# Ten steps for the reciprocal root, and a last store's first half spread at another block and scaled by two engines

## The edit

The root's eleven instructions after the sum with epsilon become nine: a seed made in one instruction instead of two, one step with its own constants, and one longer step, instead of three equal ones. `STEPS` counts one more, for the instruction that adds epsilon. Every norm and every head uses this function. In the last block of the second network the first half's spread is put ahead of block 14 instead of 19; after it VectorE multiplies feature blocks 0 to 3 of the first half itself, reading the spread from PSUM, and GpSimd multiplies only blocks 4 to 7. SyncE's waits follow.

```diff
-RSQRT_SEED = float(0x5F3759DF)
+RSQRT_SEED = float(0x5F1FFFF9)
+RSQRT_A, RSQRT_B = 0.703952253, 2.38924456
...
-STEPS = 12
+STEPS = 10
...
-            for a, made in enumerate((ya_made, y_made)):
+            for a in range(2):
                 at = slice(a * HALF, (a + 1) * HALF)
                 for d, n in STORES:
-                    sp.wait_ge(made, d + n)
+                    if a == 1:
+                        sp.wait_ge(y_made, d + n)
+                    elif d < KH:
+                        sp.wait_ge(yb_made, d + n)
+                    else:
+                        sp.wait_ge(ya_made, d + n - KH)
...
-                        if a == 1 and f == 19:
+                        if a == 1 and f == 14:
                             spread_half(0)
...
             pool.wait_ge(last_rinv, 1)
-            for d in range(KD):
+            for d in range(KH, KD):
                 pool.wait_ge(gained, d + 1)
                 pool.tensor_tensor(x[:, d, 0:HALF], x[:, d, 0:HALF], rinv[:, 0:HALF], ALU.mult).then_inc(ya_made, 1)
...
-                then(dve.tensor_scalar(ycol[:, c].bitcast(I32), acol[:, c].bitcast(I32), 1, None, ALU.logical_shift_right))
-                then(dve.tensor_scalar(ycol[:, c].bitcast(I32), ycol[:, c].bitcast(I32), -1.0, RSQRT_SEED, ALU.mult, ALU.add))
-                for _ in range(3):
-                    then(dve.scalar_tensor_tensor(tcol[:, c], ycol[:, c], -0.5, acol[:, c], ALU.mult, ALU.mult))
-                    then(dve.tensor_tensor(tcol[:, c], tcol[:, c], ycol[:, c], ALU.mult))
-                    then(dve.scalar_tensor_tensor(ycol[:, c], tcol[:, c], 1.5, ycol[:, c], ALU.add, ALU.mult))
+                then(dve.tensor_scalar(ycol[:, c].bitcast(I32), acol[:, c].bitcast(I32), -0.5, RSQRT_SEED, ALU.mult, ALU.add))
+                then(dve.scalar_tensor_tensor(tcol[:, c], ycol[:, c], -RSQRT_A, acol[:, c], ALU.mult, ALU.mult))
+                then(dve.tensor_tensor(tcol[:, c], tcol[:, c], ycol[:, c], ALU.mult))
+                then(dve.scalar_tensor_tensor(ycol[:, c], tcol[:, c], RSQRT_A * RSQRT_B, ycol[:, c], ALU.add, ALU.mult))
+                then(dve.tensor_tensor(tcol[:, c], acol[:, c], ycol[:, c], ALU.mult))
+                then(dve.tensor_tensor(tcol[:, c], tcol[:, c], ycol[:, c], ALU.mult))
+                then(dve.tensor_scalar(bcol[:, c], tcol[:, c], 0.375, -1.25, ALU.mult, ALU.add))
+                then(dve.tensor_tensor(bcol[:, c], bcol[:, c], tcol[:, c], ALU.mult))
+                then(dve.scalar_tensor_tensor(ycol[:, c], bcol[:, c], 1.875, ycol[:, c], ALU.add, ALU.mult))
...
                     if a == 0:
                         dve.tensor_copy(rinv[:, at], ps[:, 6, at]).then_inc(last_rinv, 1)
+                        for k in range(KH):
+                            dve.wait_ge(gained, k + 1)
+                            dve.tensor_tensor(x[:, k, at], x[:, k, at], ps[:, 6, at], ALU.mult).then_inc(yb_made, 1)
```

More of the change, by code:

```diff
@@ L131, in build_layer @@
         tcol = sb("tcol", [P, TB])
+        bcol = sb("bcol", [P, TB])
         acol = sb("acol", [P, TB])
@@ L233, in build_layer @@
         gained, last_rinv, ya_made = sem("gained"), sem("last_rinv"), sem("ya_made")
+        yb_made = sem("yb_made")
         block = ctx.enter_context(nc.Block())
```

## What the kernel has to compute

```python
def rmsnorm(x, g):
    y = xf * lax.rsqrt(jnp.mean(xf * xf, axis=-1, keepdims=True) + EPS)
    return (y * g).astype(x.dtype)

x = x + 0.5 * swiglu(rmsnorm(x, ffn1_norm), ...)          # norm 1
h = rmsnorm(x, mix_norm)                                   # norm 2
...
hm = hm * lax.rsqrt(mean(hm * hm, axis=-1) + EPS)          # one root for each of 4 heads
x = x + mix
x = x + 0.5 * swiglu(rmsnorm(x, ffn2_norm), ...)           # norm 3
return rmsnorm(x, final_norm)                              # norm 4, in two halves of the positions
```

## The kernel as it stood

| what | us |
|---|---|
| median of three runs | 929.08 (929.03 to 929.56) |
| the profiled execution's own time | 929.01 |
| span of its trace | 927.0 |
| TensorE matmuls busy | 899.7 (97%) |
| VectorE busy | 690.0 (74%) |
| ScalarE busy | 455.1 (49%) |
| GpSimd busy | 59.5 (6%) |
| first half's last root, from its first instruction on `ycol` to the end of its eleventh | 906.93 to 909.07 |
| the same for the second half | 916.43 to 919.99 |
| final eight multiplies of VectorE | 921.36 to 924.10 |

### Profiler output for the unedited kernel

One profiled execution on the slowest core, in us unless ns is written; L12 is line 12 of the kernel. 1 busy time (PEld: TensorE's weight loads), 2 busy tenths in 40 slices (PEclk: granted clock), 3 DMA queues, 4 the chain that ended last, 5 costly groups with the idle time before them and its releaser, 6 DMA issues.

```text
span 927.0 us, 15661 instructions
## 1 busy us (share of the span) xinstructions
PE 899.7 (97%) x5600; PEld 810.4 (87%) x5600; DVE 690.0 (74%) x1186; ACT 455.1 (49%) x749; POOL 59.5 (6%) x75
## 2 busy tenths in 40 slices
PE   8989999999999999999989999999999999999994
PEld 6779999999888888888878788999999999788884
DVE  7889999999643434678887679899999998533335
ACT  5655656666332223544772355566656665323220
POOL 5000000000000000001444200000000000000002
PEclk9999999999999999999999999999999999999997
DMA  6223332332433323222222132323333332423212
GB/s 238 69 92 110 107 102 102 104 111 68 160 105 110 113 91 114 69 90 70 68 69 67 48 115 79 102 92 109 105 102 101 102 113 91 131 97 114 94 43 91
DMA packets 38996, 91.73 MB, mean 99 GB/s; under 512 B 4288, under 2 KB 6464, under 8 KB 38960
## 3 DMA queue, kind: packets, MB, share of 16 engines
q1 hardware_dynamic: 38784, 90.79, 30.0%
q0 software_dynamic: 176, 0.46, 0.2%
HBM read 89.14 MB, written 2.10 MB: 98 GB/s over the span
## 4 chain that ended last, share of the span: by engine, by line
PE 45%; DVE 31%; DMA 11%; issue 8%; ACT 4%; DVEq 1%; SPq 0%; ACTq 0%
PE ps L342 14%; PE ps L344 14%; PE ps L343 14%; DVE w_lo L1306 11%; DMA raw<-weights 10%; DVE sums L1287 3%; DVE sums L1298 3%; DVE work L1334 3%; DVE work L1340 1%; DVE work L1342 1%; DVE work L1331 1%; DVE w_lo L1192 1%; DVE w_lo L1750 1%; DVE sums L1291 1%; PE ps L383 1%
## 5 line engine op out<-in xcount | busy, mean ns | idle before, releaser
L1192 DVE TENSOR_TENSOR w_lo<-raw,w_hi 128x1024 fp32r<-128x1024 f32 x84 | 104.8, 1248 | 125.7 <-ACT w_hi L756 119.5
L342 PE MATMUL ps<-act_hi,w_hi 128*128 128x512 f32 (+1 forms) x486 | 185.2, 381 | 2.0 <-DVE act_lo L1198 1.6
L344 PE MATMUL ps<-act_hi,w_lo 128*128 128x512 f32 (+1 forms) x486 | 184.5, 380 | 0.0
L343 PE MATMUL ps<-act_lo,w_hi 128*128 128x512 f32 (+1 forms) x486 | 184.5, 380 | 0.0
L437 PE MATMUL ps<-xg_hi,w_hi 128*128 128x256 f32 x608 | 175.5, 289 | 2.2 <-DVE work L1318 1.9
L438 PE MATMUL ps<-xg_lo,w_hi 128*128 128x256 f32 x608 | 172.4, 284 | 0.0
L439 PE MATMUL ps<-xg_hi,w_lo 128*128 128x256 f32 x608 | 172.4, 284 | 0.0
L756 ACT ACTIVATE w_hi<-raw 128x1024 fp32r<-128x1024 f32 x76 | 80.2, 1057 | 167.4 <-PE ps L344 164.3
L437 PE MATMUL ps<-xe_hi,w_hi 128*128 128x256 f32 x456 | 128.4, 282 | 4.0 <-ACT work L832 2.4
L439 PE MATMUL ps<-xe_hi,w_lo 128*128 128x256 f32 x456 | 128.4, 282 | 0.0
L438 PE MATMUL ps<-xe_lo,w_hi 128*128 128x256 f32 x456 | 127.1, 279 | 0.0
(11 more groups left out here) (189 smaller groups left out, 1409.2 us busy)
## 6 DMA issues: line engine op xcount, KB each, us to landing
raw<-weights SPq DMA_DIRECT2D x85, 512.0 KB, 3.3
raw<-weights SPq DMA_DIRECT2D x152, 256.0 KB, 2.6
first<-weights SPq DMA_DIRECT2D x8, 256.0 KB, 6.1
x<-x_t SPq DMA_DIRECT2D x8, 256.0 KB, 6.3
out<-x SPq DMA_DIRECT2D x6, 256.0 KB, 2.2
out<-x SPq DMA_DIRECT2D x4, 128.0 KB, 2.1
arena<-pool_w POOLq DMA_DIRECT2D x1, 256.0 KB, 3.9
vec<-vecs SPq DMA_DIRECT2D x1, 73.5 KB, 1.9
```

Of the source, the lines that this page charges most:

```text
L342: pe.matmul(acc, hi, m_hi, start=first, stop=False)
L343: pe.matmul(acc, hi, m_lo, start=False, stop=False)
L344: return pe.matmul(acc, lo, m_hi, start=False, stop=last)
L1192: dve.tensor_tensor(w_lo[:, k % SLOTS], raw[:, k % RAWS], f32(w_hi[:, k % SLOTS]), ALU.subtract).then_inc(lo_made, 1)
```

## A guess before measuring

The prediction took TensorE to bound the kernel until its last product near 912.9 us, then the second half's VectorE chain. It summed 929.1 - 2.3 (end) - 0.8 (mixer) = 926.0 us, range 924.8 to 927.1.

## Timing with the edit

The edit hardly moved the run time (-0.25%).

The changed kernel takes 927.76 us, median of 18 runs (926.10 to 929.68), against 929.63 us for the kernel before beside it (18 runs, 928.75 to 931.96). The ratio is 0.9975 with a 95% interval of 0.9969 to 0.9981: about 2.3 us faster, between 1.8 and 2.9. The forecast was 926.0 us, range 924.8 to 927.1, so the direction was right and the time lies outside the range. The three runs of before that were known at that time had a median of 929.08.

A forecast was written before the change was run, and what follows sets the result against it.

The forecast's parts named there:

- The sum for the end: Second half's VectorE chain after TensorE's last product: 0.4 + 0.1 + 1.4 + 0.4 = 2.3 us to be won.
- 0.4 for the square: End stretch, second half: the square, 0.83 us against 0.42 for its twin, no longer overlaps GpSimd's multiplies; 0.4 us won.
- 1.4 for the root instructions: End stretch: root instructions slowed beside GpSimd, 0.64 us against 0.17, run free; 3 x 0.48 = 1.4 us won.
- 0.4 for two instructions fewer: Second half's root on VectorE is two instructions shorter at 0.2 us each; 0.4 us won on the end chain.
- 0.1 of the 0.3 of the x update: End stretch: the x update, some 0.3 us too long, still overlaps GpSimd's multiplies; only 0.1 us of it won.
- VectorE's four multiplies cost nothing: Last block: VectorE's own multiplies, 0.34 us each, fill 910.7 to 912.1 us, where it was idle; cost nothing.
- 0.8 us in the mixer: Two mixer heads have TensorE wait 2.0 us for the root; 0.4 us each can go, 0.8 us won.
- The slower way put forward: VectorE's four multiplies each held up by a whole GpSimd multiply, 4 x 1.15 = 4.6 us; about 930.0; slower: 0.02.
- 1.0 for the mean: Within the slower way: the clock falls before the second half's mean, whose 1.0 us doubles.

## Looking back

### Why the prediction was right about the end and wrong about the middle

The main cause of the measured gain is the contention between GpSimd and VectorE in the last 14 us. While GpSimd multiplied the first half of x, VectorE's x update took 0.74 us, its square 0.83 and three tiny root instructions 0.64 each; with the spread five blocks earlier and GpSimd's share halved they take 0.42, 0.42 and 0.17. With that part alone the kernel ran at 0.9981 of the time before (0.9970 to 0.9993) and the stretch after the last product fell from 14.0 to 11.9 us; with the shorter root alone it ran at 0.9994 (0.9983 to 1.0005) and the stretch fell to 13.65. Together they make 11.5 us and the measured 0.9975.

**The sum for the end: 2.3 us forecast, 2.5 measured.** It had 0.4 for the square, 1.4 for the root instructions, 0.4 for two instructions fewer and 0.1 of the 0.3 of the x update. All held but the last: the whole 0.3 came, because GpSimd's four multiplies took 2.81 us instead of four times 0.73 (2.9) and ended 0.05 us after the update began, where the forecast had them overlap by 0.2. That VectorE's four multiplies cost nothing was right too, but only for the earlier spread: with the spread left at block 19 they held the chain up by 0.7 us. They ran at full speed beside GpSimd, 1.40 us for four; they read one operand from PSUM, and no VectorE instruction of the end stretch that does so was stretched in any of these kernels.

The Trainium skill, page "SBUF — State Buffer", section "SBUF: two separate sides", says that VectorE and GpSimd share a port pair that one of them holds for a whole instruction, that a VectorE instruction needs it in a two-port mode or, against a GpSimd instruction that reads SBUF, with two operands in SBUF, and that whoever starts first has it. By that rule, the traces agree: the instructions stretched from 0.42 to 0.74 or 0.83 have two SBUF operands or a single SBUF source, the ones from PSUM (0.42 us for `work<-ps,rinv`, 0.16 for `acol<-ps`) are not touched, and in the mixer the later of the two is the one that pays.

**The step that failed: 0.8 us in the mixer.** The forecast read that TensorE waits 2.0 us for the root in two heads, took 0.4 off each, and counted it as time saved. TensorE's waits there did fall by 0.8, to 1.2 us, but the next waits took it back. Rows of VectorE in the kernel before, then in the changed one, show it: the product with the probabilities in head 0, their low part (for the three passes), the same product in head 1, the split of the weights, and the column of head 2.

```profile
453.92 1.49 DVE L1576 TENSOR_TENSOR arena<-arena,ps 128x1280 f32<-128x1280 f32 x1
...
460.24 1.49 DVE L1581 TENSOR_TENSOR act_lo<-arena,act_hi 128x1280 fp32r<-128x1280 f32 x1
...
477.38 1.49 DVE L1576 TENSOR_TENSOR arena<-arena,ps 128x1280 f32<-128x1280 f32 x1 [0.68 <-ACT arena L1028]
...
480.20 1.24 DVE L1192 TENSOR_TENSOR w_lo<-raw,w_hi 128x1024 fp32r<-128x1024 f32 x1 [0.74 <-ACT w_hi L756]
...
482.78 0.15 DVE L1594 COPY qcol<-ps 128x4 f32<-128x4 f32 x1
```

```profile
454.33 1.49 DVE L1587 TENSOR_TENSOR arena<-arena,ps 128x1280 f32<-128x1280 f32 x1
...
460.26 1.49 DVE L1592 TENSOR_TENSOR act_lo<-arena,act_hi 128x1280 fp32r<-128x1280 f32 x1
...
477.40 1.49 DVE L1587 TENSOR_TENSOR arena<-arena,ps 128x1280 f32<-128x1280 f32 x1 [1.08 <-ACT arena L1036]
...
480.23 1.82 DVE L1200 TENSOR_TENSOR w_lo<-raw,w_hi 128x1024 fp32r<-128x1024 f32 x1 [0.74 <-ACT w_hi L764]
...
483.11 0.15 DVE L1605 COPY qcol<-ps 128x4 f32<-128x4 f32 x1
```

From the first row to the second it is 6.32 us before and 5.93 after: head 0's root really gives 0.39. From the second to the third it is 17.14 both times: head 1's 0.4 turns into VectorE's wait for ScalarE's exponentials, 1.08 us instead of 0.68. From there to the column of head 2 it is 5.40 before and 5.71 after: 0.3 is lost at the split of the weights. Net 0.08 us. The timeline of GpSimd, before and then changed, shows who stood in the way:

```profile
480.32 1.99 POOL L1157 TENSOR_TENSOR key_sum<-arena 128x384 f32<-128x384 f32 x1
```

```profile
479.95 1.02 POOL L1165 TENSOR_TENSOR key_sum<-arena 128x384 f32<-128x384 f32 x1
```

Before, VectorE's split began 0.12 us ahead of GpSimd's key sum, and GpSimd paid (1.99 us for an instruction of 1.02). Now TensorE is done 0.4 us earlier with what GpSimd's sum waits for, GpSimd begins 0.28 us ahead of the split, and VectorE pays (1.82 us for 1.24), on the path. TensorE's wait for head 2's column goes from 1.04 to 1.69 us. In six traces this order goes with the length of the root. The four kernels whose roots all have eleven instructions have VectorE first by 0.11 to 0.12 us and the split at 1.23 or 1.24; the two whose roots all have nine have GpSimd first by 0.28 us and the split at 1.82. The long root does not guard against the loss, though: with nine instructions in the norms and the head roots alone put back to eleven, two splits still took 1.81 and 2.02 us, having missed by 0.01 and 0.08 us. Why they missed there is open. What is shown is that the head roots bring nothing that can be measured: that kernel ran at 0.9972 (0.9961 to 0.9982), the full change at 0.9975.

It is not that the head roots lie off the path. With all four cut to their first instruction, which leaves the heads scaled only roughly, the kernel ran at 0.9939 (0.9922 to 0.9955), some 3.3 us faster than the full change (1.9 to 4.9). By its trace 2.5 us of that come from head 0, where the root delays the low part that ScalarE's exponentials wait for. The forecast looked at TensorE's waits, saw two heads, and missed that one of them was bound by ScalarE. It also missed that head 0's root is itself stretched: its eleven instructions took 3.71 us in the kernel before (456.50 to 460.21), beside GpSimd's sums and masks, where the eleven of the first half's last root took 2.14.

**The start and the range.** The forecast subtracted 3.1 us from 929.08, the median of three runs; beside the changed kernel the one before has 929.63 and a spread of 3.2 us. Without the 0.8 and from 929.63 the sum is 929.63 - 2.5 = 927.1, against 927.3 by the ratio (0.9975 x 929.63) and 927.76 by the median. The range of 924.8 to 927.1 took three runs within 0.5 us for the whole scatter. So the range was missed for two reasons of like size, the 0.8 us that did not come and a start 0.55 us too low: from a start of 929.08 the measured ratio would have given 926.8, inside the range.

**The other side.** The slower way put forward, VectorE's multiplies held up by whole GpSimd multiplies, did not happen: they ran at 0.35 us each, not 1.15. Its sum was off besides: with the 0.8 us of the mixer that the forecast itself counted, 2.3 us late and 1.0 for the mean come to 929.3 and not 930.0.

### What to carry to other kernels

Read the busy time of an instruction against its twin in a quiet stretch: here three tiny instructions of 0.64 us against 0.17 named 1.4 of the 2.5 us won. Move work of GpSimd out of the stretch where VectorE alone sets the end, and let VectorE take a share if it is idle and reads PSUM. A wait of the busiest engine is not yet time to be won: follow the other engines' chains to the next wait, and ask whether an earlier release makes a GpSimd instruction begin just ahead of a VectorE one.

### What the hardware showed that had not been expected

TensorE's granted clock fell to half for some microseconds in the middle of most of the eight profiled executions, at two places, near 60 us and near 485 us. Three had it only near 60, two only near 485, two at both, and the kernel with only the multiplies shared had it nowhere before the end. The stretches of the changed kernel around 485 us (window: us, busy time and instructions of PE, PEld, DVE, ACT, POOL, then granted clock, DMA share, GB/s):

```profile
480.00:484.00 4.00, 2.31 (x14) 1.68 (x12) 3.67 (x6) 2.35 (x4) 3.34 (x3) 1.00 0.18 43
484.00:488.00 4.00, 4.00 (x14) 3.25 (x15) 3.59 (x12) 0.00 (x0) 0.00 (x0) 0.63 0.22 90
488.00:492.00 4.00, 4.00 (x25) 3.54 (x24) 1.44 (x3) 1.67 (x3) 0.00 (x0) 0.94 0.00 0
```

TensorE had been busy 2.31 of the 4 us ahead of it, with a wait of 1.69 us for head 2's column, and then ran at 1.2 GHz with full work: from head 2's column to head 3's spread this execution needs 1.6 us more than the one before. In the kernel before the same clock fell at 63.7 us and left no delay: the two kernels are 0.4 us apart both ahead of that place and from 83 us on. The place is not tied to the shorter root, as the kernel with only the spread moved, with the old root and 2.95 of 4 us busy, had it near 485 us too:

```profile
484.00:488.00 4.00, 4.00 (x13) 3.17 (x12) 3.42 (x14) 0.00 (x0) 0.00 (x0) 0.63 0.00 0
```

Nor does the longer wait bring it about by itself: the kernel with the head roots put back had the same 2.31 us busy and the same wait of 1.69 us, and no fall, and the kernel before had 2.96 of 4 us busy and none. What decides it is open. How much of the scatter of the times comes from the clock is open too. Over 31 runs of the kernel before, the four with a mean granted clock of 0.987 took 930.96 to 931.17 us and the three with 0.995 took 928.48 to 929.17, but the seven with 0.993 took anything from 928.09 to 931.46. What is shown is that one fall near 485 us can cost 1.6 us. So one profiled pair of executions, 927.0 and 926.7 us of span, could not have shown a gain of 2.3 us; the end stretch, read by itself, could.

The Trainium skill, page "TensorE: Matmul & The Clock Gate", section "Part 1: The HAM clock gate (the "warmup" mystery)", says that the clock gate has two levels, 1.2 and 2.4 GHz. The traces agree: the rows of single stretches without a change in them are at 1.00 or 0.50, and four spread products took 0.60 us at the one and 1.23 at the other.
